# Ten of the gates' weight units multiplied as plain fp32 instead of as a split pair

**Trace summary.** One profiled execution on the slowest core, in us unless ns is written; L12 is line 12 of the kernel. 1 busy time (PEld: TensorE's weight loads), 2 busy tenths in 40 slices (PEclk: granted clock), 3 DMA queues, 4 the chain that ended last, 5 costly groups with the idle time before them and its releaser, 6 DMA issues.

```text
span 500.9 us, 6994 instructions; the slowest of 8 cores (494.2 to 500.9 us)
## 1 busy us (share of the span) xinstructions
PE 432.7 (86%) x2704; PEld 310.3 (62%) x2704; DVE 423.9 (85%) x714; ACT 292.1 (58%) x392; POOL 21.9 (4%) x42
## 2 busy tenths in 40 slices
PE   0559999989999999999979576887899889999884
PEld 0238788978989989876655243434465556556552
DVE  4899979984987867868899999999996989998772
ACT  3987684252551451548974569554666676756650
POOL 2000000010100000010300000000000000000000
PEclk9869999999999999999988899999999999999988
DMA  8999992687967656659964555587689999999960
GB/s 225 341 337 310 250 300 81 196 247 181 234 207 180 206 190 165 237 172 263 316 253 164 171 196 190 202 277 253 194 294 323 319 328 319 340 343 344 327 239 13
DMA packets 27152, 121.83 MB, mean 243 GB/s; under 512 B 11072, under 2 KB 11392, under 8 KB 13856
## 3 DMA queue, kind: packets, MB, share of 16 engines
q1 hardware_dynamic: 24688, 113.62, 70.3%
q0 software_dynamic: 2432, 7.78, 6.0%
HBM read 117.36 MB, written 4.01 MB: 242 GB/s over the span
## 4 chain that ended last, share of the span: by engine, by line
PE 46%; DVE 35%; DMA 12%; issue 3%; ACT 2%; SPq 1%; POOL 0%; DVEq 0%; ACTq 0%
PE ps L385 42%; DVE w_lo L904 17%; DMA raw<-in_wts 12%; DVE t L889 9%; DVE H L889 2%; PE ps L456 2%; PE ps L467 1%; ACT w_hi L645 1%; PE ps L507 1%; DVE sp_x L889 1%; DVE mixed_b L1285 1%; SPq L280 1%; DVE est L889 1%; DVE ga L1283 0%; PE ps L592 0%
## 5 line engine op out<-in xcount | busy, mean ns | idle before, releaser
L904 DVE TENSOR_TENSOR w_lo<-raw,w_hi 128x1024 fp32r<-128x1024 f32 x204 | 241.0, 1220 | 29.1 <-ACT w_hi L645 28.0
L645 ACT ACTIVATE w_hi<-raw 128x1024 fp32r<-128x1024 f32 x204 | 204.6, 1053 | 85.1 <-DMA raw<-in_wts 42.9
L385 PE MATMUL ps<-w_hi,x_hiB 128*80 128x512 f32 (+2 forms) x256 | 105.3, 411 | 49.9 <-DVE w_lo L904 49.9
L385 PE MATMUL ps<-w_hi,x_loB 128*80 128x512 f32 (+2 forms) x256 | 101.6, 397 | 0.0
L385 PE MATMUL ps<-w_lo,x_hiB 128*80 128x512 f32 (+2 forms) x256 | 101.3, 396 | 0.0
L385 PEld LDWEIGHTS ps<-w_hi,x_hiB 128*80 128x80 f32 (+1 forms) x256 | 40.5, 158 | 80.2 <-DVE w_lo L904 49.4
L385 PEld LDWEIGHTS ps<-w_lo,x_hiB 128*80 128x80 f32 (+1 forms) x256 | 40.5, 158 | 20.6 <-issue 3.5
L385 PEld LDWEIGHTS ps<-w_hi,x_loB 128*80 128x80 f32 (+1 forms) x256 | 40.7, 159 | 15.9 <-issue 2.7
L385 PE MATMUL ps<-x_hiA,w_hi 128*128 128x264 f32 x128 | 36.8, 288 | 1.4 <-DVE w_lo L904 1.4
L385 PE MATMUL ps<-x_loB,w_hi 128*128 128x264 f32 x128 | 36.6, 286 | 0.0
L385 PE MATMUL ps<-x_hiB,w_lo 128*128 128x264 f32 x128 | 36.5, 285 | 0.0
(11 more groups left out here) (338 smaller groups left out, 619.0 us busy)
## 6 DMA issues: line engine op xcount, KB each, us to landing
raw<-in_wts SPq DMA_DIRECT2D x102, 1024.0 KB, 8.1
x_rawB<-in_xB SPq DMA_DIRECT2D x4, 528.0 KB, 13.6
x_rawA<-in_xA SPq DMA_DIRECT2D x4, 528.0 KB, 25.8
u_scr<-ev POOLq DMA_DIRECT2D x8, 264.0 KB, 4.7
ub<-u_scr SPq DMA_DIRECT2D x32, 66.0 KB, 6.0
f_scr<-fsb POOLq DMA_DIRECT2D x1, 1024.0 KB, 12.7
cst<-in_c_in POOLq DMA_DIRECT2D x1, 1024.0 KB, 8.6
bias<-f_scr POOLq DMA_DIRECT2D x2, 384.0 KB, 6.8
```

Source lines behind the costliest of these rows:

```text
L385: ins = mm(out, l, r, start=first and i == 0, stop=last and i == 2)
L645: A(w_hi[i % HIS][:], raw[n % RAWS][:, PART * h:PART * h + PART], ACT.Copy).then_inc(w_hi_done, 1)
L904: v.tensor_tensor(w_lo[n % RAWS][:, c], raw[n % RAWS][:, c], w_hi[i % HIS][:].bitcast(F32), ALU.subtract).then_inc(w_split, 1)
```

**Timings so far.**

| | before |
|---|---|
| time, median of 3 runs | 502.51 us (501.69 to 503.74) |
| span of the profiled execution, slowest core | 500.9 us |
| spans of the eight cores | 494.2 to 500.9 us |
| TensorE matmul busy | 432.7 us (86%) |
| VectorE busy | 423.9 us (85%) |
| ScalarE busy | 292.1 us (58%) |
| GpSimd busy | 21.9 us (4%) |
| chain that ended last | TensorE 46%, VectorE 35%, DMA 12%, rest 7% |

**Computes.**

```python
h = _rmsnorm(x, norm_gain) @ w_in
u, z_a, q, k, v, z_b, g_a, g_b = jnp.split(h, SPLITS, axis=-1)
...
y_ssm, h_re, h_im = _s5(u, ...)          # associative scan over the tokens
o = _band_attention(q, k, v, rel_bias, sinks)
...
g = jax.nn.gelu(y_ssm, approximate=False)
br_a = g * jax.nn.sigmoid(g @ w_glu + b_glu) * jax.nn.silu(z_a)
br_b = o_attn * jax.nn.silu(z_b)
mixed = jax.nn.sigmoid(g_a) * (br_a @ w_out_a) + jax.nn.sigmoid(g_b) * (br_b @ w_out_b)
return x + mixed @ w_o
```

**Change tried.** Ten units, every second one from 42 to 60, are used as plain fp32 from the raw buffer: TensorE waits for their load only and makes 4 matmuls of 512 columns instead of 12. ScalarE and VectorE skip them; the scan stage that stood between the halves of such a unit stays in its place in the order. GpSimd adds hi and lo of the 80 own tokens once into `x_own`, which lies over columns of the split tokens that are no longer read. The indices of the split buffers now count split units only (`NTH`).

```diff
--- before.py
+++ after.py
@@ -64,6 +64,8 @@
 
 UB_LAG = 7
 
+NATIVE = (42, 44, 46, 48, 50, 52, 54, 56, 58, 60)
+
 
 def add(name, parts):
     for k in range(parts):
@@ -83,6 +85,8 @@
 for name in ("wo2", "wo3"):
     add(name, 4)
 N_UNITS = len(UNITS)
+SPLIT = [n for n in range(N_UNITS) if n not in NATIVE]
+NTH = {n: i for i, n in enumerate(SPLIT)}
 GROUPS = IN_GROUPS + GATES + ["ob0", "ob1", "gl0", "gl1", "ob2", "ob3", "oa0", "oa1", "oa2", "oa3",
                               "wo0", "wo1", "wo2", "wo3"]
 KTS = {n: 8 if n[:2] in ("ob", "gl", "oa") else KT for n in GROUPS}
@@ -148,6 +152,7 @@
 
     x_hi = {h: at("x_hi" + h, o, [P, KT, HALF], F32R) for h, o in (("A", XAo), ("B", XBo))}
     x_lo = {h: at("x_lo" + h, o + KT * HALF, [P, KT, HALF], F32R) for h, o in (("A", XAo), ("B", XBo))}
+    x_own = at("x_own", XBo, [P, KT, HALF])[:, :, 0:OWN]
     x_raw = {h: at("x_raw" + h, o, [P, KT, HALF]) for h, o in (("A", XAo + KT * HALF), ("B", place["PW"]))}
 
     raw = [at(f"raw{i}", place["RAW"] + UNIT * i, [P, UNIT]) for i in range(RAWS)]
@@ -237,6 +242,7 @@
 
         w_loaded = [sem(f"w_loaded{i}") for i in range(RAWS)]
         w_hi_done, w_split, w_used = sem("w_hi_done"), sem("w_split"), sem("w_used")
+        x_joined = sem("x_joined")
         x_loaded = {h: [sem(f"x{h}_loaded{i}") for i in range(4)] for h in "AB"}
         x_hi_done, x_split, x_sq, sq_added = sem("x_hi_done"), sem("x_split"), sem("x_sq"), sem("sq_added")
         r_read = sem("r_read")
@@ -353,6 +359,8 @@
 
             pool.wait_ge(w_used, 2 * (last_unit("u7") + 1))
             nc.gpsimd.memset(bblk[:], 0.0).then_inc(blk_zeroed, 1)
+            nc.gpsimd.tensor_tensor(x_own, x_hi["B"][:, :, MAIN0:HALF].bitcast(F32),
+                                    x_lo["B"][:, :, MAIN0:HALF].bitcast(F32), ALU.add).then_inc(x_joined, 1)
             store_u(HT - 1)
             pool.wait_ge(misc_done, TASK["V3"] + 1)
             for t in range(HT):
@@ -391,13 +399,28 @@
 
             def weights(n, h, c, width):
                 s = h * PART + c
-                return w_hi[(2 * n + h) % HIS][:, c:c + width], w_lo[n % RAWS][:, s:s + width]
+                return w_hi[(2 * NTH[n] + h) % HIS][:, c:c + width], w_lo[n % RAWS][:, s:s + width]
+
+            def whole(n):
+
+                name, k4 = UNITS[n]
+                pe.wait_ge(w_loaded[n % RAWS], 16 * (n // RAWS + 1))
+                pe.wait_ge(x_joined, 1)
+                if k4 == 0:
+                    pe.wait_ge(g_free, GROUPS.index(name) - 1)
+                for j in range(4):
+                    kt = 4 * k4 + j
+                    ins = mm(ps[0:OWN, bank_of(name), :], x_own[:, kt], raw[n % RAWS][:, WB * j:WB * j + WB],
+                             start=kt == 0, stop=kt == KT - 1)
+                    if j == 1:
+                        ins.then_inc(w_used, 1)
+                ins.then_inc(w_used, 1)
 
             def unit(n):
                 name, k4 = UNITS[n]
                 for h in range(2):
 
-                    pe.wait_ge(w_split, 2 * n + h + 1)
+                    pe.wait_ge(w_split, 2 * NTH[n] + h + 1)
                     if name[0] == "u":
                         m = int(name[1])
                         if h == 0:
@@ -627,7 +650,10 @@
 
             pe.wait_ge(filled, 1)
             for n in range(N_UNITS):
-                unit(n)
+                if n in NATIVE:
+                    whole(n)
+                else:
+                    unit(n)
                 run(n)
 
         @block.scalar
@@ -639,9 +665,10 @@
                 for h in range(2):
                     if h == 0:
                         act.wait_ge(w_loaded[n % RAWS], 16 * (n // RAWS + 1))
-                    i = 2 * n + h
+                    i = 2 * NTH[n] + h
                     if i >= HIS:
-                        act.wait_ge(w_used, i - HIS + 1)
+                        m, k = divmod(i - HIS, 2)
+                        act.wait_ge(w_used, 2 * SPLIT[m] + k + 1)
                     A(w_hi[i % HIS][:], raw[n % RAWS][:, PART * h:PART * h + PART], ACT.Copy).then_inc(w_hi_done, 1)
 
             def x_round(h, i):
@@ -876,7 +903,8 @@
 
                     x_square("A", n - 5)
                     x_round("A", n - 5)
-                hi(n)
+                if n not in NATIVE:
+                    hi(n)
                 for f in after.get(n, ()):
                     f()
 
@@ -895,10 +923,14 @@
 
             def lo(n):
 
+                if n in NATIVE:
+                    if n in between:
+                        between[n]()
+                    return
                 for h in range(2):
                     if h and n in between:
                         between[n]()
-                    i = 2 * n + h
+                    i = 2 * NTH[n] + h
                     c = slice(PART * h, PART * h + PART)
                     dve.wait_ge(w_hi_done, i + 1)
                     v.tensor_tensor(w_lo[n % RAWS][:, c], raw[n % RAWS][:, c], w_hi[i % HIS][:].bitcast(F32),
```

**Effect.** Faster: a run takes 3.8% less time than it did.

The kernel became faster: 0.9619 of the kernel before (95% interval 0.9594 to 0.9645), about 483.3 us against 502.4, a gain of (1 - 0.9619) x 502.4 = 19.1 us. In a later run of five rounds the same kernel had 0.9622 (0.9600 to 0.9645).

What follows compares the result with a forecast made beforehand. The prediction took VectorE to bound the 122 us stage and TensorE to become its limit at about 106 us; the 16 us saved, with the DMA-bound stretch moving forward whole, gave 502.5 - 16 = 486.5 us, range 479 to 494.

Steps and rivals of the forecast that it cites:

- The main cause: In the stage from 244 to 366 us, twenty split halves of 1.13 us, 22.6 us of VectorE, leave the chain.
- That DMA only moves: From 366 to 480 us, DMA is busy 0.99 at 328 GB/s; the stretch gives nothing itself but moves forward whole.
- TensorE as the new limit: In the stage, TensorE's busy time goes from 96.80 to 107.3 us and limits it at about 105 to 108 us.
- Two terms of the sum: TensorE in the stage: plain units of 4.0 us against 2.95 add 10.5 us for ten, onto 96.80 us busy.
- a better clock: TensorE in the stage: denser packing and a better clock than the 0.93 granted take back a little.
- The addition of the tokens, expected to be hidden: GpSimd gains one addition, expected to be hidden long before unit 42.
- The sum: Whole kernel: 502.5 us less 16 us from the stage gives 486.5 us.
- The feared way to the other side: Tasks between units tie the scan to TensorE, adding its 10.5 us serially; 513 us, with slower given 0.03.

**Why the prediction was right in its size and wrong in two steps.**

**The main cause.** The gain comes from VectorE: twenty halves of the weight split, 1.13 us each, 22.6 us, left the chain that bound the stage from the last inputs of the recurrence's tree to its output task. With two VectorE operations of that size put back into each plain unit the ratio to the kernel before was 1.0019 (0.9988 to 1.0051), against 0.9619 (0.9594 to 0.9645) without them. With as much ScalarE work as its roundings put back, the four cores at a granted clock of 0.97 to 0.98 took 476.5 to 480.1 us, as in the changed kernel (476.0 to 481.7). The prediction named this cause and these 22.6 us.

**That DMA only moves.** It was forecast that the stretch after the stage, where DMA is busy 0.99 of the time at 328 GB/s, gives nothing but moves forward whole. It did: afterwards it shows 1.00 and 328 GB/s, and on core 5 the time from the output task to the end is 130.9 us before and 130.5 after (131.2 in the repeated run). In the stage DMA rose from 0.64 to 0.80 and did not become the limit.

**The step that failed: TensorE as the new limit, with 107.3 us of busy time and a stage of 105 to 108 us, so that the stage shrinks from 122 by 16 us and not by 22.6.** Counted as there, from the tree's first VectorE operation to the output task, it went from 122.8 to 101.9 us (means of four cores), 20.9 us less. When half of the columns of the plain units were left out, TensorE's busy time in the stage fell by 11.9 us on core 5, and the kernel's ratio stayed at 0.9618 (0.9579 to 0.9657). Two terms of the sum were mis-sized. The plain unit was priced by two attention products that take 1.00 us for each matmul; it measured 3.43 us in place of 4.0, and a split unit among them mostly 2.80 in place of 2.95, so ten units add about 6.3 us and not 10.5. The Trainium skill says in "FP8 and Floating Point Precision", section TensorE Precision Notes, that a true fp32 matmul makes four passes through the array; the trace comes near it, with 3.43 / 4 = 0.86 us for 512 columns against a step of 0.23 us between the fp32r matmuls, 3.7 to one.

The other term weighed more: 10.5 us were added to a busy time of 96.80 us as if that stayed as it was. It did not. From the last input of the recurrence's tree to its output task TensorE was busy 99.00 us before on core 5, and 97.86 us in the changed kernel, where 99.00 + 6.3 would be 105.3. With VectorE's work put back, TensorE runs the instructions of the changed kernel and is busy 103.62 us: the same work costs 5.8 us more when it is stopped more often. The trace shows two parts. One is the clock: before, 27 split matmuls of this stretch started 0.43 us apart, at the lower level of 1.2 GHz, and in the changed kernel 8 did; 19 x 0.20 us is 3.8 us. The prediction had mentioned a better clock, as "a little". The other is the stops: TensorE waited 24 times for the split before, 26.5 us in all, and 8 times after, 7.1 us. Around a stop the last matmul counts with its whole 0.40 us and not with the 0.23 us to the next start, and the first one takes 0.30 us to the next start and not 0.23. That is 0.24 us for each stop by this estimate, and 3.8 us for 16 stops. Together the two give 7.6 us, against a gap of 105.3 - 97.86 = 7.4 us. A plain unit waits for its load alone, so it runs where TensorE stood before, and the split unit behind it more often finds its data ready.

The forecast was not wrong in everything that it said of TensorE: in the changed kernel the chain of waits lies on it for the last 43 us of the stage. But it was not the only limit, as the run with half of the columns shows, and the stage came out 4 us shorter than forecast (101.9 against 106).

**The addition of the tokens, expected to be hidden.** It was not hidden from VectorE. While GpSimd adds 128x1280 fp32 for 2.99 us, a VectorE multiplication of 128x512 takes 3.46 us and not 0.69, and the last matmul of the recurrence's inputs starts 2.5 us later. ScalarE's readout behind it swallows more than half of that. In the kernel's time no cost of it can be measured: with the addition left out the ratio is 0.9623 against 0.9622 with it on the same chip. The step was wrong as to the mechanism, and its price was inside the measurement's uncertainty.

**The sum.** The forecast took 16 us off and 19.1 us came off (502.4 x 0.0381). On the four cores at a clock of 0.97 the terms are 20.9 us off the stage and 1.3 us of a later start of the tree: 19.6 us at the output task, and 19.7 us at the end of the span (means 498.3 and 478.6 us). That 486.5 us lies only 3.2 us from the measured time is partly luck: the gain of the stage was forecast 4.9 us too small, and the unforeseen later start took 1.3 us back. The feared way to the other side, that the tasks between the units tie the recurrence to TensorE and its longer units are added one by one (513 us), did not happen: the kernel took about 483 us, and even with VectorE's work put back the time was 504.71 us against 503.5 for the kernel before.

**What to carry to other kernels.**

Where one engine's preparation of data bounds a stage and the engine behind it waits, let the second do more for a part of the tiles without the preparation; here such tiles alternated with prepared ones, and no other order was run. When you then ask which engine is the new limit, don't just add new work to its busy time: look at its waits and its granted clock first. Work put into a gap need not lengthen the stage, and here the busy time of the rest fell by about 7 us as the stops went from 24 to 8. And a chain of waits that lies on one engine proves no slack on the others; here the chain was TensorE's for 43 us, and 11.9 us less of TensorE brought nothing.

**What the runs showed of the hardware.**

A GpSimd addition of two SBUF operands held the VectorE operation that started behind it to its end, and did not just slow it: 3.46 us in place of 0.69 beside an addition of 2.99 us, and 3.40 in place of 0.76 beside one of 3.05 us, on every core. Without the addition the same operation took 0.69 us. An operation that had started ahead of the addition was not lengthened (0.69 us). The Trainium skill's "GPSIMD Engine Reference", section 8, Key points, says that GpSimd shares its SBUF interfaces with VectorE and that they contend when VectorE's instruction has two SBUF inputs; the trace agrees, the held operations having two. GpSimd's memset of 128x2048 (1.81 us), which reads nothing, held nothing: a VectorE multiplication with two SBUF inputs that began 0.5 us before its end took its usual 0.69 us. Idle GpSimd is thus not a free place for an elementwise operation of two inputs next to a busy VectorE. The addition took about 2.8 us from VectorE (3.46 less 0.69); on VectorE itself it would have taken some 1.5 us, an estimate from the 1.22 us of a subtraction of 128x1024.
